# Normed rows of a decoder layer transposed by transfers from ScalarE's queue, SBUF to SBUF, in place of TensorE and PSUM

### What does this kernel compute?

```python
def layer_norm(x, g, b):
    xf = x.astype(jnp.float32)
    mu = xf.mean(-1, keepdims=True)
    var = jnp.mean(jnp.square(xf - mu), -1, keepdims=True)
    return ((xf - mu) * lax.rsqrt(var + LN_EPS) * g + b).astype(x.dtype)

# x: (2, 4096, 2048) float32; w_out (2048, 2048), w_gate, w_up (2048, 5632), w_down (5632, 2048)
mix = jnp.concatenate([o_dil, o_sg, o_mem], axis=-1) @ w_out[l]
x = layer_norm(DEEPNORM_ALPHA * x + mix, ln1_g[l], ln1_b[l])
f = (jax.nn.silu(x @ w_gate[l]) * (x @ w_up[l])) @ w_down[l]
x = layer_norm(DEEPNORM_ALPHA * x + f, ln2_g[l], ln2_b[l])
```

### Which lines change?

The two transposing steps, TensorE into PSUM and ScalarE's copy out of it, are replaced by one DMA transpose for each tile, started from ScalarE's queue right after the casts of that tile, from `xb` straight into `x1T`. Its completion is counted on two semaphores, one for each `xb` buffer. The casts into an `xb` buffer, the first gate group of each token half, the sums of halves, and the first weight sums wait on these. Sixteen fewer turns of the PSUM ring are handed out.

```diff
@@ -367,6 +367,7 @@
         p_ready = [sem(f"p_ready{i}") for i in range(4)]
         rdm_ready, rden = sem("rdm_ready"), sem("rden")
         e_added, e_high, e_low = sem("e_added"), sem("e_high"), sem("e_low")
+        xt_in = [sem("xt_in0"), sem("xt_in1")]
         ln1_var, ln1_std, x1_piece, xb_piece = sem("ln1_var"), sem("ln1_std"), sem("x1_piece"), sem("xb_piece")
         ln2_var, ln2_std, y_piece = sem("ln2_var"), sem("ln2_std"), sem("y_piece")
         dve_step, act_step, dve_ws = sem("dve_step"), sem("act_step"), sem("dve_ws")
@@ -391,6 +392,11 @@
 
         def of_unit(n):
             return FA - NC + n + 1
+
+        def wait_transposed(e, half):
+
+            for i in range(2):
+                e.wait_ge(xt_in[i], 32 * (half + 1))
 
         def wait_normed(e, heads):
 
@@ -701,16 +707,6 @@
                     wo_mm(1, 0, held[1], j)
                 weighted(*SEQ[-1])
 
-                def transposes(t):
-                    e.wait_ge(xb_piece, 3 * t + 3)
-                    for half in range(2):
-                        pb = begin(("tr", t, half))[:, :].bitcast(BF16)
-                        for kk in range(8):
-                            k = half * 8 + kk
-                            ins = e.transpose(out=pb[:, kk * 128:(kk + 1) * 128], in_=xb[t % 2][:, k * 128:(k + 1) * 128],
-                                              identity=identb[:, :])
-                        ins.then_inc(full[PS["tr", t, half][0]], 1)
-
                 def wo_c0(t):
                     ps = begin(("wo0b", t))
                     if t < 2:
@@ -743,20 +739,14 @@
                             ps = begin(("wo", t, c))
                             for j in range(16):
                                 wo_mm(c, t, ps, j)
-                    if t >= 2:
-                        transposes(t - 2)
-
 
                 for n, (f, tb) in enumerate(GU_ORDER):
                     if tb == 0:
                         e.wait_ge(gu_in[f % 3], 16 * (f // 3 + 1))
                     if f == 0:
-                        for t in range(4 * tb, 4 * tb + 4):
-                            wait_free(e, ("tr", t, 1))
+                        wait_transposed(e, tb)
                     w = gu[f % 3]
                     group(("gate", f, tb), lambda k: w[:, k, 0:128], lambda k: x1T[:, k, tb * 512:(tb + 1) * 512])
-                    if n in (1, 2):
-                        transposes(5 + n)
                     group(("up", f, tb), lambda k: w[:, k, 128:256], lambda k: x1T[:, k, tb * 512:(tb + 1) * 512])
 
 
@@ -1040,27 +1030,22 @@
                 def ln1_copies(t):
 
                     if t >= 2:
-                        wait_full(e, ("tr", t - 2, 1))
+                        e.wait_ge(xt_in[t % 2], 16 * (t // 2))
                     for i, (cs, src) in enumerate(((slice(0, 512), xc0[:, t, :]), (slice(512, 1280), xr[t % 3][:, 0:768]),
                                                    (slice(1280, 2048), xr[t % 3][:, 768:1536]))):
                         e.wait_ge(x1_piece, 3 * t + i + 1)
                         e.copy(out=xb[t % 2][:, cs], in_=src).then_inc(xb_piece, 1)
 
                 def transposed(t):
-                    for half in range(2):
-                        name = ("tr", t, half)
-                        wait_full(e, name)
-                        e.copy(out=x1T[:, half * 8:half * 8 + 8, t * 128:(t + 1) * 128],
-                               in_=bank(name)[:, :].bitcast(BF16).rearrange("p (k d) -> p k d", d=128)).then_inc(free[PS[name][0]], 1)
+                    e.wait_ge(xb_piece, 3 * t + 3)
+                    e.dma_start_transpose(out=x1T[:, :, t * 128:(t + 1) * 128], in_=xb[t % 2][:, :]).then_inc(xt_in[t % 2], 16)
 
                 for t in range(8):
                     if t >= 1:
                         ln1_copies(t - 1)
+                        transposed(t - 1)
                     e.wait_ge(ln1_var, t + 1)
                     e.sqrt(out=mv_c[:, t, 2:3], in_=mv_c[:, t, 2:3]).then_inc(ln1_std, 1)
-                    if t >= 2:
-                        transposed(t - 2)
-
                 for n, (f, tb) in enumerate(GU_ORDER):
                     name = ("gate", f, tb)
                     wait_full(e, name)
@@ -1069,8 +1054,6 @@
                     e.activation(out=sge[n % 2][:, :], in_=bank(name)[:, :], func=AF.Silu).then_inc(free[PS[name][0]], 1)
                     if n == 1:
                         ln1_copies(7)
-                        transposed(6)
-                    if n == 2:
                         transposed(7)
 
                 def down_copies(n):
@@ -1465,7 +1448,7 @@
                     w, s = gu[f % 3], ws[i % 2]
                     e.wait_ge(gu_in[f % 3], 16 * (f // 3 + 1))
                     if i == 0:
-                        wait_full(e, ("tr", 7, 1))
+                        wait_transposed(e, 1)
                     if i >= 2:
                         wait_full(e, ("m5", f - 2))
                     e.tensor_tensor(out=s[:, 0:16, :], in0=w[:, :, 0:128], in1=w[:, :, 128:256], op=ALU.add)
@@ -1485,12 +1468,10 @@
                     e.tensor_tensor(out=hT_ap(f, slice(tb * 512, (tb + 1) * 512)), in0=bank(name)[:, :], in1=sge[n % 2][:, :],
                                     op=ALU.mult).then_inc(free[PS[name][0]], 1)
                     if n == 1:
-                        for t in range(4):
-                            wait_free(e, ("tr", t, 1))
+                        wait_transposed(e, 0)
                         e.tensor_tensor(out=XR, in0=x1T[:, 0:8, 0:512], in1=x1T[:, 8:16, 0:512], op=ALU.add).then_inc(xs_ready, 1)
                     if n == 3:
-                        for t in range(4, 8):
-                            wait_free(e, ("tr", t, 1))
+                        wait_transposed(e, 1)
                         e.tensor_tensor(out=XP, in0=x1T[:, 0:8, 0:512], in1=x1T[:, 8:16, 512:1024], op=ALU.add).then_inc(xs_ready, 1)
                         e.tensor_tensor(out=XQ, in0=x1T[:, 0:8, 512:1024], in1=x1T[:, 8:16, 512:1024], op=ALU.add).then_inc(xs_ready, 1)
                     if n == 4:
```

### What does the profiler show before the change?

The page is one execution under the profiler, slowest core; times in us unless marked ns, Lnnn a source line. Parts: engine busy times, 40 slices in busy tenths (PEclk is TensorE's granted clock), DMA queues, the critical chain, the costliest instruction groups (busy, mean ns, idle before and its releaser), DMA issues.

```text
span 1541.6 us, 25965 instructions; the slowest of 8 cores (1532.9 to 1541.6 us)
## 1 busy us (share of the span) xinstructions
PE 1506.8 (98%) x9262; PEld 854.6 (55%) x9262; DVE 974.5 (63%) x1660; ACT 320.8 (21%) x568; POOL 132.4 (9%) x184
## 2 busy tenths in 40 slices
PE   6999999999999999999999999999999999999997
PEld 2474455455555554444444478844444444688886
DVE  1663000068888888896788767776676666422576
ACT  2210001134444442234111111111211111100000
POOL 4100000000100010000111100001111110100000
PEclk9999999999999999999999999999999999999999
DMA  9999764737889284745999767666587665399132
GB/s 135 156 173 182 156 125 77 135 75 124 137 140 139 60 270 141 203 162 129 157 141 148 127 179 250 184 108 115 103 131 130 115 115 92 68 190 293 60 126 94
DMA packets 150583, 217.48 MB, mean 141 GB/s; under 512 B 55186, under 2 KB 76690, under 8 KB 148155
## 3 DMA queue, kind: packets, MB, share of 16 engines
q0 software_dynamic: 61888, 134.49, 51.5%
q1 hardware_dynamic: 85484, 76.62, 17.7%
q10 hardware_dynamic: 3087, 4.72, 1.6%
HBM read 298.61 MB, written 56.40 MB: 230 GB/s over the span
## 4 chain that ended last, share of the span: by engine, by line
PE 80%; DMA 7%; DVE 7%; issue 4%; ACT 2%; POOL 0%; DVEq 0%; ACTq 0%; SPq 0%; POOLq 0%
PE psf L765 28%; PE psf L463 15%; PE psf L857 13%; PE psf L542 10%; PE psf L774 6%; DMA gu<-wgu 3%; DMA wv<-winv 2%; PE psf L556 1%; PE psf L692 1%; DMA wsg<-winsg 1%; DMA ln1b<-ln1b 1%; DVE xr L1421 1%; DVE xr L1437 1%; PE psf L659 1%; PE psf L452 0%
## 5 line engine op out<-in xcount | busy, mean ns | idle before, releaser
L857 PE MATMUL psf<-wd,hT 128*128 128x256 bf16 x1568 | 172.6, 273 | 0.0
L857 PEld LDWEIGHTS psf<-wd,hT 128*128 128x128 bf16 x1568 | 153.4, 98 | 18.0
L765 PE MATMUL psf<-x1T,gu 128*128 128x512 bf16 x656 | 148.8, 379 | 1.5 <-DVE sb L1628 1.5
L765 PE MATMUL psf<-xs,gu 128*128 128x512 bf16 x656 | 148.3, 379 | 0.0
L765 PE MATMUL psf<-x1T,ws 128*128 128x512 bf16 x656 | 148.3, 379 | 0.0
L542 PE MATMUL psf<-xTh,wv 128*128 128x512 bf16 x512 | 125.8, 379 | 0.0
L542 PE MATMUL psf<-xTo,wv 128*128 128x512 bf16 x512 | 125.2, 379 | 0.0
L463 PE MATMUL psf<-wv,xTh 128*128 128x512 bf16 x512 | 111.2, 379 | 0.0
L765 PEld LDWEIGHTS psf<-x1T,gu 128*128 128x128 bf16 x656 | 63.9, 98 | 79.8 <-issue 3.3
L765 PEld LDWEIGHTS psf<-xs,gu 128*128 128x128 bf16 x656 | 64.2, 98 | 77.4
L765 PEld LDWEIGHTS psf<-x1T,ws 128*128 128x128 bf16 x656 | 64.2, 98 | 77.4
(11 more groups left out here) (237 smaller groups left out, 2206.2 us busy)
## 6 DMA issues: line engine op xcount, KB each, us to landing
gu<-wgu POOLq DMA_DIRECT2D x44, 1024.0 KB, 8.7
xTh<-xTh POOLq DMA_DIRECT2D x8, 1024.0 KB, 45.7
wv<-winqk POOLq DMA_DIRECT2D x8, 1024.0 KB, 9.2
wob<-wout POOLq DMA_DIRECT2D x4, 2048.0 KB, 21.2
woc<-wob POOLq DMA_DIRECT2D x8, 1024.0 KB, 9.7
aR<-x1d SPq DMA_DIRECT2D x16, 512.0 KB, 5.4
x1d<-aR SPq DMA_DIRECT2D x16, 512.0 KB, 6.3
xr<-xo SPq DMA_DIRECT2D x8, 768.0 KB, 4.8
```

What stands on the lines that cost most here:

```text
L765: ins = e.matmul(ps[:, :], lhsT=w(k), rhs=x(k), start=start and k == 0, stop=stop and k == 7, skip_group_check=not start)
L857: ins = e.matmul(ps[:, 0:256], lhsT=hT_ap(FA + k, slice(t * 128, (t + 1) * 128)), rhs=wd_of(c, k), start=(k == 0), stop=(k == FB - 1))
```

### How fast was the old version?

| | |
|---|---|
| time, median of 3 runs | 1776.68 us |
| the 3 runs | 1776.68, 1791.65, 1542.56 us |
| profiled execution, its own time | 1543.15 us |
| span of its slowest core (eight cores: 1532.9 to 1541.6) | 1541.6 us |
| TensorE busy, matmuls | 1506.8 us (98%) |
| VectorE busy | 974.5 us (63%) |
| ScalarE busy | 320.8 us (21%) |
| TensorE's share of the chain that ended last | 80% |
| granted TensorE clock, as a share of 2.4 GHz | 0.997 to 0.998 |

### What was predicted before the run?

VectorE was taken to pace the norm stage, and gate(0,1), waiting for tile 7's transpose, to set its end: 713.5 + 7 + 0.3 = 720.8 instead of 718.2, so 1543.2 + 2.6 = 1546 us, range 1539 to 1580.

### What happened to the run time?

New time over old: 1.0092, so slower.

| | before | changed |
|---|---|---|
| median of the runs | 1659.62 us (4 runs, 1541.08 to 1791.65) | 1556.15 us (4 runs, 1555.18 to 1556.69) |
| profiled execution, its own time | 1543.15 us | 1556.69 us |
| span by core, lowest to highest (mean) | 1532.9 to 1541.6 us (1537.5) | 1543.4 to 1555.1 us (1549.4) |
| granted TensorE clock by core | 0.997 to 0.998 | 0.990 to 0.993 |

The other two runs before took 1541.08 and 1542.56 us. The changed kernel takes 1.0092 times as long, with a 95% interval of 1.0068 to 1.0117: about 14 us slower. That is inside 2%, and outside zero. The mean span of the eight cores rose by 11.9 us.

A forecast was written before the change was run, and what follows sets the result against it.

The forecast's parts named there:

- no change beyond 2%: Whole kernel: time within 2% of before, chance 0.78; faster by over 2% 0.02, slower by over 2% 0.20.
- 2.6 us more on the path: First gate group of token half 1: gate(0,1) starts at 720.8 instead of 718.2 us, waiting for tile 7's transfer.
- In the norm stage that buys nothing: Norm stage: VectorE needs about 12.2 us a tile, TensorE would need 10.9, so freeing TensorE only lets it run ahead.
- The strongest slower way named: Norm stage: 20 us transpose or held ScalarE queue, tiles 20 not 12.2 us, 1605 us; over 2% slower had 0.20.
- Gate(0,1) needs tile 7 in x1T: End of norm stage: xb whole at 713.5 us, TensorE there by about 713, then waiting for the transfer.
- my estimate for the transpose is 7 us, 4 to 10 being plausible: Tile 7's 0.5 MB transfer: 7 us, judged from loads and stores of 0.75 and 1 MB landing in 4.0 and 11.0.
- The rest of the kernel is unchanged and follows with the same shift.: Everything after gate(0,1): only shifted by 2.6 us, so 1543.2 becomes 1546 us.

### Why was the prediction wrong?

It forecast 1546 us, no change beyond 2%, from 2.6 us more on the path. The measured time is 1556.15 us, 1.0092 times that before (1.0068 to 1.0117): about 14 us more. That lies inside the range of 1539 to 1580, but two of the three causes were in none of the sum's terms. The largest single cause is that issuing a DMA transpose holds ScalarE's queue, with the square root that VectorE waits for behind it: 5.6 of the 12.8 us by which this stretch grew, mean of eight cores. The longer way of the last tile, tile 7, through the DMA engines makes 5.0 and a halved clock behind TensorE's wait 2.2.

- *"In the norm stage that buys nothing"*, since VectorE sets the pace there. This much held: taking the transposes off TensorE shortened the stage on no core. But the sum had nothing for the stage, and that step failed. It left ScalarE's sequencer out of the loop although the square root of each tile passes through it. An issue took 3.7 to 4.4 us for most tiles, which VectorE's other work hides, but 7.0 to 8.9 us for tile 0, and 4.7 to 5.8 us for tile 6, behind which VectorE has nothing else to do. On the slowest core VectorE waited 3.46 and 3.80 us there (0.40 at the second place before). From the first to the last cast the stage went from 88.3 to 93.9 us; with the transposes issued by SyncE it was 88.3 again and the kernel took 1549.35 us, 1.0028 times the time before (some 3 us of that gain lie behind the stage, where the way from the last cast to gate(0,1) fell to 6.4 us). On SyncE the issues were as long, but nothing that VectorE waits for stood behind them.
- *The strongest slower way named was a queue held so long that the square root comes late, priced at 62 us and 1605 us.* The mechanism was there, the price wasn't: it was taken to hit every tile for 7.8 us, and it hit two of eight for about 3 us each. As a term of the likeliest case, with some 5 us, it would have put the forecast near 1551.
- *Gate(0,1) needs tile 7 in x1T, and "my estimate for the transpose is 7 us, 4 to 10 being plausible".* The right place, and the term was too small, though inside its own 4 to 10: that product, the first gate group of token half 1, started 9.6 us after the last cast and not 7.3, against 4.6 before. Alone the transfer needs about what was estimated: with the next loads held back it was 6.3 us. What was missed is that SyncE starts 1 MB of other loads in the middle of it, which costs 3.3 us on average; on one of the eight cores the transfer took 6.3 us even so, and why is not shown. The Trainium skill, "DMA: Bandwidth & Descriptors", under "Issuing engines are not separate DMA queues", says that transfers of all issuing engines run on the same 16 DMA engines and interleave. The trace agrees: the loads came from SyncE and the transpose from ScalarE, and holding the loads back took 3.3 us off the way. The same section of the Trainium skill calls the sequencer's time to start a transfer usually small beside the transfer; here it was 4.3 of 6.3 us, and the measurement decides.
- *"The rest of the kernel is unchanged and follows with the same shift."* This step failed too, by 2.2 us. TensorE stood still for 13.25 us on the slowest core, the granted clock went from 1.00 to 0.50, and the 96 matmuls behind took 23.4 us. With 56 matmuls put into the wait they took 20.9 us, the clock at 1.00. That kernel took 1554.4 us, 1.0062 times the time before; on seven of eight cores the added matmuls ended after the transfer had landed, so they gave some of the gain away. The Trainium skill, "TensorE: Matmul & The Clock Gate", section "Wait — 56ns, not 53.3ns?", gives 215.7 ns from start to start of such a matmul at 2.4 GHz; the trace agrees within 1%, with 20.88 / 96 = 0.2175 us.
- *The rival that was not in the prediction,* that the 16,640 packets of 256 B crowd the DMA engines for everything else, is refuted as a cause of the loss: with all eight transfers still running, but issued by SyncE, the kernel took 1.0028 times the time before, and with seven of the eight transfers issued by SyncE and tile 7 on TensorE 1.0024 times (1.0013 to 1.0034). Of that remainder 1.7 us is pauses and slow matmuls, since TensorE, having less to do, waits for gu and for the last cast; the rest stays open.

What made issuing tile 0 take twice as long as a later one was not tried. It shows on both queues (7.8 to 9.9 us on SyncE).

### What carries over to other kernels?

A transfer costs its issuing engine time in that engine's own order: look at what stands behind the issue on that queue and who waits for it, and give a transpose to the queue on which nobody waits. Work taken off an engine that wasn't the limit bought nothing here, and it turned into pauses that halved TensorE's clock and cost time later. Where the last piece of a stage is on the path, keep it on the short way: with sixteen transposes and two copies it was 4.6 us from the cast to the next group, with the transfer at least 6.2.

### What did the runs show of the hardware?

- Issuing one DMA transpose of 128 x 2048 bf16, SBUF to SBUF, held the sequencer for 3.7 to 4.4 us in most cases, on ScalarE as on SyncE; the first one for 6.9 to 9.9 us, some others, the seventh above all, for up to 6.4. The store x1d<-xr of 0.75 MB on SyncE mostly holds it for 0.43 us.
- From issue to use the 0.5 MB transpose needed 6.1 to 6.5 us with the loads held back, of which the issue is 4.3, while a store of 0.75 MB landed in 4.3 us. The Trainium skill, "Advanced Engine Details and Errata", section "X-Bar Transpose (TRN2)", has transposing DMAs as fast as regular ones. Here one moved 0.5 / 6.3 = 0.08 MB per us against 0.75 / 4.3 = 0.17, so a single one of this size, measured from the issue, was about half as fast, and the measurement decides.
- A 0.5 MB transpose went through as 2,080 packets (16,640 for eight), 2,048 of them of 256 B.
